# A hybrid encoder step on eight cores: the softmax denominator is inverted through 32x32 transposes, the decode chain is placed later, and values travel without their ones

## The edit

The reciprocal: the denominators of each head are transposed in 32x32 blocks from PSUM to DEN. As the 64 rows of a denominator are alike, column 0 of each transposed block holds 32 different ones, and 16 columns (RCP, 128x16) hold all of a pair. They get the small addend, a reciprocal of 128x16, and a second transpose, with each column broadcast 32 times, puts them back in DEN.

The values: memory and VXB hold 64 columns per tile and head, with four tiles interleaved element by element. One eviction of 128x512 with an output step of 4 elements takes the place of two of 128x256, and one store per block that of four. On the reading side the ones lie still in SBUF, between the values' buffers, and the stationary operand is read over both with a step of 4 elements. The mask of the first block becomes a bias of the exponential.

The decode chain: d_start is called after the block's value units, not before its latents, and takes other buffers. Also T1 is dropped (krope multiplies in place).

```diff
-    T1 = sb("T1", [128, 4, 32], F32)
-    VX = [sb("VX%d" % i, [128, 8, 128], BF16) for i in range(2)]
+    VXB = sb("VXB", [128, 8, 256], BF16)
-    VS = [sb("VS%d" % i, [128, 8, 128], BF16) for i in range(3)]
+    VSO = sb("VSO", [128, 13, 256], BF16)
+    RCP = sb("RCP", [128, 16], F32)
...
+    def XPOSE(out, in_, reads, writes):
+        P.op([("dve", 0.17 + nfree(in_) * 0.00105, lambda: nc.vector.transpose(out=rv(out), in_=rv(in_)))], reads, writes)
...
+    for i in range(7):
+        MEMSET("pool", VSO[:, 2 * i, :], 1.0, [rVO])
...
     def v_expand(b, s, bk):
-            i = VXring.next()
-            base = VX[i][:].rearrange("p (a b) d -> p a (b d)", b=2)
-            for par in range(2):
-                CP(AD if par else DA, base[:, :, par * 192:par * 192 + 64],
-                   PS[b3][:, :].rearrange("p (a b d) -> p a b d", a=4, b=2)[:, :, par, :], [PSR[b3]], [rVX[i]])
-            DMA("sp", vs_s[:, :, t, :].rearrange("h p d -> p h d"), VX[i][:], [rVX[i]], [rVSS[t]], rVX[i])
+            CP(AD, VXB[:].rearrange("p h (d t) -> p (h d) t", t=4)[:, :, s], PS[b3][:, :], [PSR[b3]], rVX)
+            if s == 3:
+                DMA("sp", vs_s[:, :, b, :].rearrange("h p e -> p h e"), VXB[:], rVX, [rVSS[b]], rVX[0])
...
     def P_block(b, bk, dstart=False):
         x_front(b, bk)
-        if dstart:
-            d_start(bk)
         kv_latent(b, own, bk)
         units = [lambda: kv_trans(b, bk)]
         units += [lambda p=p: k_expand(b, p, bk) for p in range(4)]
         units += [lambda s=s: v_expand(b, s, bk) for s in range(4)]
+        if dstart:
+            units += [lambda: d_start(bk)]
         units += [lambda: kv_end(b, bk)]
...
     def attention(k_, sbk, abk):
-                DMA("sp", VS[i][:], vs_s[h, :, t0:t0 + 8, :], rVSS[t0:t0 + 8], [rVS[i]], rVS[i])
+                DMA("sp", VSO[:, 4 * i:4 * i + 4, :].rearrange("p (f u) e -> p f u e", f=2)[:, :, 1, :],
+                    vs_s[h, :, 2 * c:2 * c + 2, :], rVSS[2 * c:2 * c + 2], [rVS[i]], rVS[i])
...
+                    bias = CST[:, C_KB:C_KB + 1] if c == 0 and t2 < 4 // nb else None
...
-                        MM(PS[ab][:, lo:512], VS[i][:, tt, :], PTp[:, q * 512:q * 512 + n], t0 + tt == 0,
-                           t0 + tt == ntile - 1, [rVS[i]] + rPTp, [PSR[ab]])
+                        u = 4 * i + 2 * (tt // 4) + 1 - par
+                        vo = VSO[:, u:u + 2, :].rearrange("p u (c t) -> p (u c) t", t=4)[:, :, tt % 4]
+                        MM(PS[ab][:, lo:512], vo, PTp[:, q * 512:q * 512 + n], t0 + tt == 0,
+                           t0 + tt == ntile - 1, [rVS[i], rVO] + rPTp, [PSR[ab]])
             if par == 0:
                 CP(AD, OSB[0:64, :], PS[ab][0:64, :], [PSR[ab]], [rOSB])
-                TS("dve", DEN[0:64, :], PS[ab][64:128, :], 1e-30, None, ALU.add, None, [PSR[ab]], [rDEN])
+                XPOSE(DEN[0:64, :], PS[ab][64:128, :], [PSR[ab]], [rDEN])
             else:
                 CP(AD, OSB[64:128, :], PS[ab][64:128, :], [PSR[ab]], [rOSB])
-                TS("dve", DEN[64:128, :], PS[ab][0:64, :], 1e-30, None, ALU.add, None, [PSR[ab]], [rDEN])
-                RECIP(DEN[:], DEN[:], [rDEN], [rDEN])
+                XPOSE(DEN[64:128, :], PS[ab][0:64, :], [PSR[ab]], [rDEN])
+                TS("dve", RCP[:], DEN[:].rearrange("p (b c) -> p b c", c=32)[:, :, 0], 1e-30, None, ALU.add, None,
+                   [rDEN], [rRCP])
+                RECIP(RCP[:], RCP[:], [rRCP], [rRCP])
+                XPOSE(DEN[:].rearrange("p (b c) -> p b c", c=32), bcol(RCP[:], 32), [rRCP, rDEN], [rDEN])
                 TT("dve", OT[:, pr, :], OSB[:], DEN[:], ALU.mult, [rOSB, rDEN], [rOT[pr]])
...
     def d_start(bk):
-        DMA("sp", XM[1][0:ND, :], xsh_d, (), rXM[1], rXM[1][0])
-        norm_tr(ND, XM[1][0:ND, :], rXM[1], XNP[0][0:ND, :], rXNP[0], bk, XNTD[:, :, :], [rXNTD])
+        DMA("sp", GFIN[0:ND, :], xsh_d, (), [rGF], rGF)
+        norm_tr(ND, GFIN[0:ND, :], [rGF], WF[0][0:ND, :], rWFb[0], bk, XNTD[:, :, :], [rXNTD])
```

More of the change, by code:

```diff
@@ L42 @@
 C_GQ = 224
+C_KB = 232
 C_FLAG = 227
 C_SMASK = 228
-C_NCOL = 232
+C_NCOL = 233
 class Res:
@@ L161, in schedule @@
         for o in rec:
-            o.prio = o.step + lead.get(o.th, 1.0) * o.pos / acc[(o.th, o.step)]
+            base, ln = lead.get((o.th, o.step), (o.step, lead.get(o.th, 1.0)))
+            o.prio = base + ln * o.pos / acc[(o.th, o.step)]
             if o.dma is not None:
@@ L399 @@
 class BSet:
-    __slots__ = ("XC", "XCB", "CKVB", "KRAW", "T1", "KR", "KRB", "KTC", "KTRR", "PTH", "RX", "RA", "RV", "rXC", "rXCB",
-                 "rCKVB", "rKRAW", "rT1", "rKR", "rKRB", "rKTC", "rKTRR", "rPTH", "rRX", "rRA", "rRV", "TABK", "rTABK")
+    __slots__ = ("XC", "XCB", "CKVB", "KRAW", "KR", "KRB", "KTC", "KTRR", "PTH", "RX", "RA", "RV", "rXC", "rXCB",
+                 "rCKVB", "rKRAW", "rKR", "rKRB", "rKTC", "rKTRR", "rPTH", "rRX", "rRA", "rRV", "TABK", "rTABK")
 class Ring:
@@ L414, in next @@
         return r
+LEAD = dict(P=0.9, W=0.9)
 def build_program():
@@ L478, in build_program @@
     kr2_s = dscr("kr2_s", [64, SEQ])
-    vs_s = dscr("vs_s", [NH, 128, NTILE, 128])
+    vs_s = dscr("vs_s", [NH, 128, NBLK, 256])
     xm_s = dscr("xm_s", [HALF, D], F32)
@@ L729, in build_program @@
     rX0 = [rXT[0], rXT[1], rQT[0:4], rQT[4:8]]
-    rT1 = res("t1")
-    IDF = T1[:].rearrange("p s e -> p (s e)")
+    rT1 = res("osb")
+    IDF = OSB[:, 0:128]
     for i in range(4):
@@ L789, in build_program @@
     MEMSET("pool", KRB[:], 0.0, [rKRB])
-    def vx_ones(i):
-        return VX[i][:].rearrange("p (a b) d -> p a (b d)", b=2)[:, :, 64:192]
     for j in range(4):
         CP("pool", CKVB[:, j, 256:257], FLAG, [rC], [rCKVB])
-    for i in range(2):
-        MEMSET("pool", vx_ones(i), 1.0, [rVX[i]])
-        TS("pool", vx_ones(i), vx_ones(i), FLAG, 1.0, ALU.mult, ALU.mult, [rC, rVX[i]], [rVX[i]])
+    rVO = res("vso_ones")
+    for i in range(7):
+        MEMSET("pool", VSO[:, 2 * i, :], 1.0, [rVO])
     for k in range(8):
@@ L823, in build_program @@
     rJK = res("jk")
-    rKRAW, rT1, rKR = [res(n) for n in ("kraw", "t1", "kr")]
+    rKRAW, rKR = [res(n) for n in ("kraw", "kr")]
     rKTC, rKTRR = res("ktc"), res("ktrr")
@@ L840, in build_program @@
     rVS = [res("vsb%d" % i) for i in range(3)]
-    rOSB, rDEN = res("osb"), res("den")
+    rOSB, rDEN, rRCP = res("osb"), res("den"), res("rcp")
     rOT = [res("ot%d" % p) for p in range(4)]
@@ L853, in build_program @@
     KPring = Ring([0, 1])
-    VXring = Ring([0, 1])
-    SA.XC, SA.XCB, SA.CKVB, SA.KRAW, SA.T1, SA.KR, SA.KRB = XC, XCB, CKVB, KRAW, T1, KR, KRB
+    SA.XC, SA.XCB, SA.CKVB, SA.KRAW, SA.KR, SA.KRB = XC, XCB, CKVB, KRAW, KR, KRB
     SA.KTC, SA.KTRR, SA.PTH, SA.RX, SA.RA, SA.RV = KTC, KTRR, PTH, RX, RA, RV
     SA.TABK, SA.rTABK = TABK, rTABK
-    SA.rXC, SA.rXCB, SA.rCKVB, SA.rKRAW, SA.rT1, SA.rKR, SA.rKRB = rXC, rXCB, rCKVB, rKRAW, rT1, rKR, rKRB
+    SA.rXC, SA.rXCB, SA.rCKVB, SA.rKRAW, SA.rKR, SA.rKRB = rXC, rXCB, rCKVB, rKRAW, rKR, rKRB
     SA.rKTC, SA.rKTRR, SA.rPTH, SA.rRX, SA.rRA, SA.rRV = rKTC, rKTRR, rPTH, rRX, rRA, rRV
@@ L862, in ht_set @@
         t.RX = ht(1030, F32, "p (a w) -> p a w", a=2)
-        t.KRAW, t.T1, t.KR, t.TABK = [ht(128, F32, "p (s e) -> p s e", s=4) for _ in range(4)]
+        t.KRAW, t.KR, t.TABK = [ht(128, F32, "p (s e) -> p s e", s=4) for _ in range(3)]
         t.rTABK = res("b_tabk")
@@ L871, in ht_set @@
         assert hto[0] <= NPAIR * 512
-        t.rXC, t.rXCB, t.rCKVB, t.rKRAW, t.rT1, t.rKR, t.rKRB, t.rKTC, t.rKTRR, t.rPTH = [
-            res("b_" + n) for n in ("xc", "xcb", "ckvb", "kraw", "t1", "kr", "krb", "ktc", "ktrr", "pth")]
+        t.rXC, t.rXCB, t.rCKVB, t.rKRAW, t.rKR, t.rKRB, t.rKTC, t.rKTRR, t.rPTH = [
+            res("b_" + n) for n in ("xc", "xcb", "ckvb", "kraw", "kr", "krb", "ktc", "ktrr", "pth")]
         t.rRX = [res("b_rx0"), res("b_rx1")]
@@ L888, in build_program @@
     SC.RA, SC.RV, SC.rRA, SC.rRV = RA, RV, rRA, rRV
-    SBres = [SB.rXC, SB.rXCB, SB.rCKVB, SB.rKRAW, SB.rT1, SB.rKR, SB.rKRB, SB.rKTC, SB.rKTRR, SB.rPTH, SB.rTABK] + SB.rRX
+    SBres = [SB.rXC, SB.rXCB, SB.rCKVB, SB.rKRAW, SB.rKR, SB.rKRB, SB.rKTC, SB.rKTRR, SB.rPTH, SB.rTABK] + SB.rRX
     MEMSET("dve", HTf[:, 0:1], 0.0, rWst + rHT + SBres)
@@ L895, in build_program @@
     rKRS = [res("krs%d" % b) for b in range(NBLK)]
-    rVSS = [res("vss%d" % t) for t in range(NTILE)]
+    rVSS = [res("vss%d" % t) for t in range(NBLK)]
     rXMS = [[res("xms%d_%d" % (k, s)) for s in range(4)] for k in range(NOWN)]
@@ L934, in krope @@
         v4 = lambda T: T[:Pn, 0:ns, :].rearrange("p s (a e) -> p s a e", a=2)
-        TT("pool", v4(cur[0].T1), v4(cur[0].KRAW), cos4, ALU.mult, [cur[0].rKRAW, rtab], [cur[0].rT1])
         TT("pool", cur[0].KR[:Pn, 0:ns, 0:16], cur[0].KRAW[:Pn, 0:ns, 16:32], sin3, ALU.mult, [cur[0].rKRAW, rtab], [cur[0].rKR])
         TT("pool", cur[0].KR[:Pn, 0:ns, 16:32], cur[0].KRAW[:Pn, 0:ns, 0:16], sin3, ALU.mult, [cur[0].rKRAW, rtab], [cur[0].rKR])
```

(23 more changed lines are left out.)

## What the kernel has to compute

```python
def mla_block(q_lat, q_rope, c_kv, k_rope, q_pos, k_pos):
    s = jnp.einsum("bqhr,bkr->bhqk", q_lat, c_kv) + jnp.einsum("bqhe,bke->bhqk", q_rope, k_rope)
    s = s.astype(jnp.float32) * SCALE
    mask = (k_pos[None, :] // CHUNK) <= (q_pos[:, None] // CHUNK)  # block-causal chunk mask
    s = jnp.where(mask[None, None], s, NEG)
    p = jax.nn.softmax(s, axis=-1).astype(c_kv.dtype)
    return jnp.einsum("bhqk,bkr->bqhr", p, c_kv)
...
    o_lat = mla_attend(q_lat, q_rope, all_ckv, all_krope, pos, k_pos)
    o_mla = jnp.einsum("bthr,rhv->bthv", o_lat, w_uv).reshape(b, t, MLA_WIDTH)
...
    x = x + jnp.concatenate([o_mla, o_rg], axis=-1) @ w_out
    up = rmsnorm(x, norm_ffn_g) @ w_ffn_up  # (B,T,2*FF_DIM)
    upc, new_ff_buf = causal_dwconv(up, ff_buf, w_ffn_conv, b_ffn_conv)
    x = x + (jax.nn.gelu(upc[..., :FF_DIM]) * upc[..., FF_DIM:]) @ w_ffn_down
```

## The kernel as it stood

| | before |
|---|---|
| median of 3 runs | 3043.53 us |
| the profiled execution's own time | 3037.96 us |
| its span, slowest core | 3036.9 us |
| PE busy | 2672.2 us, 88% |
| ACT busy | 2134.0 us, 70% |
| DVE busy | 1968.7 us, 65% |
| POOL busy | 1031.0 us, 34% |
| DMA | 507.52 MB in 338689 packets, 113214 of them under 512 B |
| chain that ended last | PE 68%, issue 9%, DVE 9%, ACT 6%, POOL 4%, DMA 3% |
| PE busy in 0 to 150, 150 to 300, 300 to 450 us | 66.42, 106.32, 114.30 us |
| PE busy in 1400 to 1800, 2600 to 2800 us | 378.43, 199.59 us |

### One profiled run, no edit

One profiled execution on the slowest core, in us unless ns is written; L12 is line 12 of the kernel. 1 busy time (PEld: TensorE's weight loads), 2 busy tenths in 40 slices (PEclk: granted clock), 3 DMA queues, 4 the chain that ended last, 5 costly groups with the idle time before them and its releaser, 6 DMA issues.

```text
span 3036.9 us, 59635 instructions; the slowest of 8 cores (3015.8 to 3036.9 us)
## 1 busy us (share of the span) xinstructions
PE 2672.2 (88%) x15784; PEld 1442.4 (47%) x15784; DVE 1968.7 (65%) x2897; ACT 2134.0 (70%) x3320; POOL 1031.0 (34%) x1785
## 2 busy tenths in 40 slices
PE   3576687798999999989999999999998989999697
PEld 2232333364456444644455444654444545556456
DVE  3757598848983889358863788437884266652393
ACT  3557487747775788668876888668886678876372
POOL 4533266323541444135421343213421112220162
PEclk9788899999999999999999999999999999999798
DMA  8847487765465645565556555575556565665444
GB/s 207 153 102 187 129 256 219 215 201 165 141 177 181 175 139 169 158 203 145 158 177 197 160 147 161 172 208 152 151 158 136 152 182 153 172 167 170 134 127 129
DMA packets 338689, 507.52 MB, mean 167 GB/s; under 512 B 113214, under 2 KB 142334, under 8 KB 338364
## 3 DMA queue, kind: packets, MB, share of 16 engines
q1 hardware_dynamic: 324508, 489.81, 55.8%
q0 software_dynamic: 13856, 13.90, 3.6%
HBM read 445.76 MB, written 79.56 MB: 173 GB/s over the span
## 4 chain that ended last, share of the span: by engine, by line
PE 68%; issue 9%; DVE 9%; ACT 6%; POOL 4%; DMA 3%; DVEq 0%; SPq 0%; ACTq 0%; POOLq 0%
PE PSUM L598 66%; ACT PT L617 2%; PE PSUM L601 2%; DVE AC L668 2%; DVE XC L668 1%; POOL STS L673 1%; DMA wdn_s<-w_dn 1%; DMA XT<-xp 1%; DVE DEN L693 1%; POOL AC L673 1%; DMA WF<-wdn_s 1%; POOL PT L639 1%; POOL STS L639 1%; ACT XNF L617 1%; ACT L617 1%
## 5 line engine op out<-in xcount | busy, mean ns | idle before, releaser
L617 ACT ACTIVATE PT<-PSUM 128x1024 bf16<-128x1024 f32 (+2 forms) x1504 | 1162.6, 798 | 397.0 <-PE PSUM L598 381.9
L598 PE MATMUL PSUM<-XN2T,WF 128*128 128x512 bf16 x2816 | 783.9, 381 | 21.3 <-DVE AC L668 13.8
L598 PE MATMUL PSUM<-QT,KX 128*128 128x512 bf16 (+2 forms) x2304 | 770.6, 374 | 26.8 <-ACT PT L617 25.1
L598 PE MATMUL PSUM<-PT,VS 128*128 128x512 bf16 (+2 forms) x2304 | 716.5, 375 | 81.5 <-ACT PT L617 44.5
L668 DVE SCALAR_TENSOR_TENSOR AC<-PSUM,CST,AC 128x511 f32<-128x511 f32 x704 | 515.3, 741 | 69.8 <-ACT AC L617 44.2
L598 PE MATMUL PSUM<-WF,HT 128*128 128x256 bf16 x2816 | 449.3, 273 | 9.6 <-DMA WF<-wdn_s 9.2
L598 PEld LDWEIGHTS PSUM<-XN2T,WF 128*128 128x128 bf16 x2816 | 268.6, 98 | 329.8 <-issue 53.9
L598 PEld LDWEIGHTS PSUM<-PT,VS 128*128 128x128 bf16 x2304 | 215.4, 98 | 336.6 <-issue 202.2
L598 PEld LDWEIGHTS PSUM<-QT,KX 128*128 128x128 bf16 x2304 | 223.7, 98 | 235.6 <-issue 58.5
L598 PEld LDWEIGHTS PSUM<-WF,HT 128*128 128x128 bf16 x2816 | 274.0, 98 | 120.8 <-issue 12.2
L673 POOL TENSOR_TENSOR AC<-AC 128x512 f32<-128x512 f32 x152 | 222.7, 1465 | 237.9 <-DVE AC L668 233.4
(11 more groups left out here) (284 smaller groups left out, 3677.8 us busy)
## 6 DMA issues: line engine op xcount, KB each, us to landing
WF<-wup_s SPq DMA_DIRECT2D x308, 256.0 KB, 3.0
VS<-vs_s SPq DMA_DIRECT2D x288, 256.0 KB, 3.5
WF<-wdn_s SPq DMA_DIRECT2D x160, 256.0 KB, 3.2
KX<-kr_s SPq DMA_DIRECT2D x288, 128.0 KB, 3.3
KX<-kn_s SPq DMA_DIRECT2D x288, 128.0 KB, 3.1
XT<-xp SPq DMA_DIRECT2D x62, 512.0 KB, 6.0
WR<-wrgx_s SPq DMA_DIRECT2D x64, 256.0 KB, 4.3
vs_s<-VX SPq DMA_DIRECT2D x64, 256.0 KB, 3.7
```

The source lines that it names most:

```text
L598: P.op([("pe", d, lambda: nc.tensor.matmul(rv(out), lhsT, rhs, start=start, stop=stop, **kw))], reads, writes)
L617: return ("act", d, lambda: nc.scalar.activation(out=rv(out), in_=rv(in_), func=func, **kw))
```

## Forecast, written ahead of the run

PE was taken to set the end through most of the span (busy 88%, 68% of the last-ending chain). Terms of 20, 8 and 2 us made 30 us off 3043.5, so 3013 us, range 2980 to 3045.

## Measured

New time over old: 0.9957, so close to no change.

The changed kernel took 3033.12 us (median) beside 3045.07 us for the kernel before (16 executions each); the ratio is 0.9957, 95% interval 0.9939 to 0.9976, some 13 us. Run once more in a later session it was 0.9982 (0.9970 to 0.9994), some 5 us. So it is faster by 0.2 to 0.4%, where 1% was forecast. Executions in which one half of the cores (0 to 3 or 4 to 7) runs at a lower granted clock are left out of every ratio, and as the profiled execution of after was one of them, on cores 4 to 7, its rows are of core 0 (3028.2 us, against 3036.9 us before).

What follows compares the result with a forecast made beforehand.

Steps and rivals of the forecast that it cites:

- The largest term: Reciprocal of the attention denominators on DVE: a transposed, smaller one shortens PE's 32.0 us of waits behind DEN; 20 us counted.
- The decode chain: Front of the kernel: moving the decode work later lets block 0's latent matmuls start before 53.03 us; 8 us counted.
- The values: Attention's value loads and stores: values without ones halve reads and need one store per block, not four; 2 us counted.
- The weight load: Attention's stepped stationary operand: 98 ns loads are hidden beside 375 ns matmuls and would stay hidden even if doubled.
- The feared other side: Attention's stepped weight load takes 392 ns, exposing some 150 ns at 2304 loads, 345 us; about 3360 us; slower 0.13.

## Review

### Why the forecast was right in direction and too large

**The main cause.** The change is faster by 0.2 to 0.4% (ratios 0.9957 and 0.9982 in two sessions, 5 to 13 us) where 30 us were forecast. The largest term, 20 us for the reciprocal, was too large: alone it brings a lead of 9.3 us late in the run and wins 7 us at the end. And the order of instructions, which is made anew for every kernel, gives most of the lead back at one place. The changed kernel is 12.6 us ahead of the kernel before when the 26th of the 32 pairs of heads is finished, in the mean of eight cores, and 1.1 us behind at the 27th. Between the two, at 2300 us, GpSimd now takes two copies of decode state, which wait 21.79 us for a transfer, ahead of masks that attention needs, and TensorE waits 11.3 us there in the mean of the eight cores, against 2.7 us at that place before. With those copies and one load moved later and nothing else, the lead is 12.4 us at the 26th pair and still 10.0 us at the 27th. The multiplies that finish these two pairs, on core 0 of the kernel before, the changed kernel, and the changed kernel with the copies moved (start, us, instruction):

```profile
2225.99 0.68 DVE L673 TENSOR_TENSOR OT<-OSB,DEN 128x512 bf16<-128x512 f32 x1
2323.70 0.69 DVE L673 TENSOR_TENSOR OT<-OSB,DEN 128x512 bf16<-128x512 f32 x1
```

```profile
2209.66 0.68 DVE L678 TENSOR_TENSOR OT<-OSB,DEN 128x512 bf16<-128x512 f32 x1
2323.71 0.69 DVE L678 TENSOR_TENSOR OT<-OSB,DEN 128x512 bf16<-128x512 f32 x1
```

```profile
2209.89 0.68 DVE L685 TENSOR_TENSOR OT<-OSB,DEN 128x512 bf16<-128x512 f32 x1
2308.41 0.69 DVE L685 TENSOR_TENSOR OT<-OSB,DEN 128x512 bf16<-128x512 f32 x1
```

With the copies moved the mean core is 12.1 us shorter than in the kernel before on the same chip (3016.1 and 3028.2 us). So without this wait, too, the gain is less than half of the 30 us.

**The reciprocal: right mechanism, wrong size.** The forecast took 32.0 us of TensorE waits behind the denominators as what a shorter reciprocal could win, and counted 20 us. The failed step is this share. The 32.0 us are of two kinds, here on core 0 of the kernel before and of that kernel with the transposed reciprocal alone (who waits, for what: us, times, longest):

```profile
PE PSUM L598 <- DVE OT L673: 18.2, 4, 8.6
PE PSUM L598 <- DVE DEN L638: 13.8, 14, 3.5
```

```profile
PE PSUM L599 <- DVE DEN L697: 11.9, 16, 2.1
PE PSUM L599 <- DVE OT L674: 11.3, 5, 7.3
```

Fourteen of the 18 waits, 13.8 us, end at the read of the accumulators out of PSUM, which stays: it was an add of 0.688 us and is a transpose of 0.714 us. The four waits for OT end behind the reciprocal, whose chain gets 2.2 us shorter (3.345 less 1.12 us), so they could give up some 9 us, an estimate from these rows, and not 20. Alone on the kernel before the transposed reciprocal cut the waits by 8.8 us, to 23.2 us, was 9.3 us ahead at the 26th pair, and won 7 us at the end (ratio 0.9978), for its new order has the wait at the decode state as well, 8.3 us in the mean of the eight cores. The 32.0 us were no bound either, and the price of VectorE's time is not one number: the reciprocal of 3.35 us cost 73 to 89 us beyond the changed kernel when it was put into an order made for a short one, and 20 us when the changed kernel's order was made for it. That the order of the kernel before had already hidden most of it is what these prices suggest.

**The decode chain: the term falls.** 8 us were counted because the first block's latents waited for the decode rows' chain until 53.03 us. They now start at 23.02 us, and the next matmul then waits 9.12 us. With the chain put back the first denominator is read at 201.6 us, as in the changed kernel (202.7 us), the lead at the 26th pair is 13.2 us and not 12.6 us, and the ratio, 0.9978, lies between the changed kernel's two. So the move wins nothing that these runs can tell from zero. It also meets a lower clock: on core 0 the granted clock is 0.82 and 0.70 in the first and second 50 us, against 1.00 and 0.82 before; what that costs was not tried.

**The values: mis-sized the other way.** 2 us were counted, since TensorE hardly waits for these loads. With the ones back in memory the ratio is 1.0003 and the lead at the 26th pair 7.1 us and not 12.6 us. The lean values are worth some 4 to 6 us by the leads (3.9 us where the decode chain is early) and 6 to 14 us by ratios of different sessions, in spite of costs that the forecast left out. The eviction with a step of 4 elements takes 1.3 us for 128x512 where two of 128x256 took 0.37 or 0.42 us each, and the exponential of 128x512 with a bias takes 686 ns and not 601. Both are on engines that have slack. Where the gain arises is not shown.

**The weight load: right.** The feared other side was a stepped weight load of 392 ns, in the open at each of 2304 loads. It takes 114 ns, after 98 ns, and stays behind a matmul of 375 ns. The price of that other side was also summed wrongly: 392 ns behind 375 ns leave 17 ns open, 39 us at 2304 loads, and no row gives the 150 ns and 345 us that were put in. The Trainium skill (Advanced Engine Details and Errata, section SBUF Cachelines) asks for at least two hits on a 16-byte line for full speed; a step of 4 bf16 elements gives just two, so by it the load would have stayed at 98 ns, an estimate. The trace nearly agrees: 16 ns more, and the matmuls keep their 375 ns.

**The order: the step that was missing.** The forecast added terms as if all else stood still. Here every changed duration makes a new order of some 59,600 instructions. One of its decisions, at a place that the change does not touch, took 13.7 us of lead (12.6 us ahead, then 1.1 us behind), more than the reciprocal alone had won there (9.3 us). GpSimd takes its instructions in order, as its 21.79 us with ready masks behind it show: their exponentials were done at 2302.78 us, the first mask ran at 2316.56 us. The Trainium skill (TensorE: Matmul & The Clock Gate, section Architectural detail: the array is 16× 32×32, not 1× 128×128) says the same of its queue. The parts do not add up at the end of the run: the reciprocal alone wins 7 us, the rest without it loses 15 us (ratio 1.0049), and together they win 5 to 13 us.

**What stays open.** What the wait behind GpSimd costs the slowest core: with the copies moved the ratio is 0.9960, beside 0.9957 and 0.9982 for the changed kernel in other sessions, and on the second chip, where both ran, only one execution of the moved copies can be compared. Why a late decode chain or lean values each bring a lead of some 12 us at 200 us, which do not add and shrink later. And what the lower granted clock costs: 0.957 in the mean of the compared executions of the changed kernel, 0.963 in the kernel before, 0.961 and 0.962 in the two kernels with the decode chain early and the transposed reciprocal.

### What to carry to other kernels

Where a scheduler sets the order from modelled durations, the wait behind a slow instruction is what is left after the order was built around it. Split the waits by the instruction that ends them, take from each no more than the chain in front of it gets shorter, and expect the freed time to be dealt out anew. After such a change look first for new waits at places that it does not touch, above all on an engine that takes its instructions in order and mixes work for the critical engine with copies that wait for a transfer. Compare the progress of two traces at the same point of the work, ahead of such a place and behind it: the end alone mixes what a part won with what the new order took. And run the unaltered changed kernel beside every experiment: between two sessions its ratio moved by 8 us, as much as the parts are worth.

### What the runs showed of the hardware

A cast of 128x512 from PSUM to bf16 with an output step of 4 elements takes about twice the time of a dense one: 1.301 us against 0.683 us on VectorE, 1.308 us against 0.582 us on ScalarE. Tile VXB after (ns: min/median/max), then the dense casts to KP from the groups by shape:

```profile
L691 ACT CAST VXB<-PSUM x49: 1275/1308/1359, 70.4 to 2254.6; 128x512 bf16<-128x512 f32 x49
...
L694 DVE CAST VXB<-PSUM x15: 1283/1301/1319, 85.1 to 2261.4; 128x512 bf16<-128x512 f32 x15
```

```profile
L694 DVE CAST KP<-PSUM 128x512 bf16<-128x512 f32 x42 | 28.6, 683 | 4.0 <-PE PSUM L603 3.6
...
L691 ACT CAST KP<-PSUM 128x512 bf16<-128x512 f32 x22 | 12.8, 582 | 2.1 <-PE PSUM L603 2.0
```

The exponential of 128x512 from PSUM on ScalarE, with and without a bias, from its groups by shape after:

```profile
L622 ACT ACTIVATE PT<-PSUM 128x512 bf16<-128x512 f32 x416 | 236.3, 601 | 116.3 <-PE PSUM L603 114.1 <-PE PSUM L606 0.7
...
L622 ACT ACTIVATE PT<-PSUM,CST 128x512 bf16<-128x512 f32 x128 | 84.6, 686 | 25.0 <-PE PSUM L603 24.0
```

A bias from SBUF adds 85 ns, and 88 ns at 128x1024 (1112 ns against 1024). In the kernel before all 544 of 128x512 run without a bias and take 601 ns too.
